# Embedding products spread between the gate's tiles, their weights in memory of their own

### What is the reference?

```python
        f = jnp.square(jax.nn.relu(h @ w_up[i])) @ w_down[i]
        x = x + rms_norm(f, g_post_mlp[i])

        ple_gate = jax.nn.sigmoid(rms_norm(x, g_ple[i]) @ w_ple_gate[i])
        x = x + ple_gate * (p[i] @ w_ple_proj[i])
...
    h = rms_norm_2(x, norm_g)
    proj = h @ w_in
```

### What does the change do?

The 16 embedding tiles no longer stand ahead of the gate's: five stand behind gate tile 0, six behind gate tile 1, five behind gate tile 2 of half 0. A residual tile hangs at every second embedding tile. The embedding's weights are split into high and low parts during the last two MLP tiles, into memory of their own, and no longer take part in the rotation of weight pieces. Two early gate tiles are evicted to a separate buffer. Embedding-stage squares go to a second accumulator. The sums move: to gate (0,0), gate (0,3), gate (1,3) (as before) and in2 (0,4); normalizations and gatings follow them.

```diff
--- before.py
+++ after.py
@@ -270,9 +270,9 @@
 
 
 
-    def __init__(self, k, filled, of_tile, places=4, turned=0):
-
-        self.k, self.base, self.filled, self.places, self.turned = k, len(k.piece_used), filled, places, turned
+    def __init__(self, k, filled, of_tile, places=4):
+
+        self.k, self.base, self.filled, self.places, self.turned = k, len(k.piece_used), filled, places, 0
         self.what, self.last = [], {}
         index = {}
         self.of_tile = []
@@ -815,38 +815,42 @@
     }
     stages = [("mix", 0), ("wo", 0), ("mix", 1), ("wo", 1), ("mlp", 0), ("mlp", 1), ("pp", 0), ("pp", 1),
               ("gate", 0), ("gate", 1), ("in2", 0), ("in2", 1)]
-    plan = [(st, h, i, s, m) for st, h in stages for i, (s, m) in enumerate(parts[st])]
+    in_stage = {(st, h): [(st, h, i, s, m) for i, (s, m) in enumerate(parts[st])] for st, h in stages}
+    pps, gate0 = in_stage["pp", 0] + in_stage["pp", 1], in_stage["gate", 0]
+    plan = [x for stage in stages[:6] for x in in_stage[stage]]
+    plan += gate0[0:1] + pps[0:5] + gate0[1:2] + pps[5:11] + gate0[2:3] + pps[11:16] + gate0[3:]
+    plan += [x for stage in stages[9:] for x in in_stage[stage]]
     at = {(st, h, s, m): n for n, (st, h, _, s, m) in enumerate(plan)}
 
 
-    sum_at = [("mix", 1, 2), ("wo", 1, 3), ("mlp", 0, 1), ("mlp", 0, 10), ("mlp", 1, 1), ("mlp", 1, 10), ("pp", 0, 1),
-              ("gate", 0, 1), ("gate", 1, 3), ("in2", 0, 2)]
-    sum_of = {place: acc2 if n == 2 else acc for n, place in enumerate(sum_at)}
-    summed = [("mix", 1, 0), ("wo", 1, 2), ("mlp", 0, 0), ("mlp", 0, 9), ("mlp", 1, 0), ("mlp", 1, 9), ("pp", 0, 0),
-              ("pp", 1, 1), ("gate", 1, 3), ("in2", 0, 2)]
-
-
-    residual_at = {("wo", 1, 0): (0, "g_post_mix", (6,)), ("wo", 1, 1): (0, "g_post_mix", (7,)),
-                   ("pp", 1, 0): (1, "g_post_mlp", (7,))}
+    sum_at = [("mix", 1, 2), ("wo", 1, 3), ("mlp", 0, 1), ("mlp", 0, 10), ("mlp", 1, 1), ("mlp", 1, 10), ("gate", 0, 0),
+              ("gate", 0, 3), ("gate", 1, 3), ("in2", 0, 4)]
+    sum_of = {place: acc2 if n in (2, 7) else acc for n, place in enumerate(sum_at)}
+    summed = [("mix", 1, 0), ("wo", 1, 2), ("mlp", 0, 0), ("mlp", 0, 9), ("mlp", 1, 0), ("mlp", 1, 9), ("gate", 0, 0),
+              ("gate", 0, 3), ("gate", 1, 3), ("in2", 0, 4)]
+
+
+    residual_at = {("wo", 1, 0): (0, "g_post_mix", (6,)), ("wo", 1, 1): (0, "g_post_mix", (7,))}
     normed_at = {("wo", 1, 3): (0, "g_pre_mlp", (0, 1)), ("wo", 1, 4): (0, "g_pre_mlp", (2, 3)),
                  ("wo", 1, 5): (0, "g_pre_mlp", (4, 5)), ("wo", 1, 6): (0, "g_pre_mlp", (6, 7)),
-                 ("gate", 0, 1): (1, "g_ple", (0, 1, 2)), ("gate", 0, 2): (1, "g_ple", (3, 4, 5)),
-                 ("gate", 0, 3): (1, "g_ple", (6, 7)),
+                 ("gate", 0, 4): (1, "g_ple", (0,)), ("gate", 0, 5): (1, "g_ple", (1, 2, 3)),
+                 ("gate", 0, 6): (1, "g_ple", (4, 5)), ("gate", 0, 7): (1, "g_ple", (6, 7)),
                  ("gate", 1, 3): (0, "norm_g_2", (0, 1, 2)), ("gate", 1, 4): (0, "norm_g_2", (3, 4)),
                  ("gate", 1, 5): (0, "norm_g_2", (5, 6, 7))}
     for t in range(6):
         residual_at["mix", 1, 2 * t + 2] = (0, "g_post_mix", (t,))
-    for t in range(7):
-        residual_at["pp", 0, t + 1] = (1, "g_post_mlp", (t,))
+    for t in range(KT):
+        residual_at[pps[2 * t + 1][:3]] = (1, "g_post_mlp", (t,))
     for t in range(KT):
         residual_at["mlp", 0, t + 1] = (1, "g_post_mix", (t,))
         normed_at["mlp", 0, t + 10] = (1, "g_pre_mlp", (t,))
         residual_at["mlp", 1, t + 1] = (0, "g_post_mlp", (t,))
         normed_at["mlp", 1, t + 10] = (0, "g_ple", (t,))
-        normed_at["in2", 0, t + 2] = (1, "norm_g_2", (t,))
-    gated_at = {("gate", 0, m + 3): ((0, m),) for m in range(5)} | {("gate", 1, m): ((0, m + 5),) for m in range(3)}
-    gated_at |= {("gate", 1, 4): ((1, 0),), ("gate", 1, 5): ((1, 1),), ("gate", 1, 6): ((1, 2),),
-                 ("gate", 1, 7): ((1, 3), (1, 4)), ("in2", 0, 0): ((1, 5), (1, 6)), ("in2", 0, 1): ((1, 7),)}
+        normed_at["in2", 0, t + 4] = (1, "norm_g_2", (t,))
+    gated_at = {("gate", 0, m + 2): ((0, m),) for m in range(3)}
+    gated_at |= {("gate", 1, 0): ((0, 3), (0, 4)), ("gate", 1, 1): ((0, 5), (0, 6)), ("gate", 1, 2): ((0, 7),)}
+    gated_at |= {("gate", 1, 6): ((1, 0),), ("gate", 1, 7): ((1, 1), (1, 2)), ("in2", 0, 0): ((1, 3), (1, 4)),
+                 ("in2", 0, 1): ((1, 5),), ("in2", 0, 2): ((1, 6),), ("in2", 0, 3): ((1, 7),)}
 
 
     squares_at = {}
@@ -858,7 +862,7 @@
             tiles_here.append((f[:, m % 8], m % 8, acc, True))
         if (st, h, i) in residual_at:
             half, _, ts = residual_at[st, h, i]
-            tiles_here += [(k.xT[:, t, cols(half)], t, acc, True) for t in ts]
+            tiles_here += [(k.xT[:, t, cols(half)], t, acc2 if s == "pp" else acc, True) for t in ts]
         tiles_here += [(k.xT[:, t, cols(half)], t, acc, True) for half, t in gated_at.get((st, h, i), ())]
         squares_at[st, h, i] = tiles_here
 
@@ -888,12 +892,19 @@
     def split_of(st, h, s, m):
         if s == "vsvw":
             return [(unit(st, h, s, m) + i // 2, i % 2) for i in range(3)]
-        return [(unit(st, h, s, m), i) for i in ((0, 1) if s == "pp" else (m % 2,))]
+        return [] if s == "pp" else [(unit(st, h, s, m), m % 2)]
 
     pieces = Pieces(k, tiles.filled, [split_of(st, h, s, m) for st, h, _, s, m in plan])
     for n, (st, h, _, s, m) in enumerate(plan):
         for one, _ in split_of(st, h, s, m):
             k.used[one] = (tiles.filled, n + 1)
+    pp_hi, pp_lo = k.data_part(16384, 2, SLOT // 2), k.data_part(18432, 2, SLOT // 2)
+    early_sigmoid = k.data(20992, 2, HALF)
+
+    def sigmoid_at(h, m):
+
+        return early_sigmoid[:, m] if h == 0 and m < 2 else f[:, m]
+
     ss_ready, ss_done = k.sem("st_ss_ready"), k.sem("st_ss_done")
     root_done, root_used = k.sem("st_root_done"), k.sem("st_root_used")
     h_ready, mix_sum, mix_ready, ff_ready = k.sem("st_h_ready"), k.sem("mix_sum"), k.sem("mix_ready"), k.sem("ff_ready")
@@ -902,11 +913,13 @@
     gates_in, p_in = k.gates_in, k.sem("p_in")
     k.p_in = p_in
     k.x_kept, k.spilled, k.rope_in = k.sem("x_kept"), k.sem("spilled"), k.sem("rope_in")
-    h_index = {("mlp", 0): 0, ("mlp", 1): KT, ("gate", 0): 2 * KT, "pp": 3 * KT, ("gate", 1): 3 * KT + 2,
-               ("in2", 0): 4 * KT + 2, ("in2", 1): 5 * KT + 2}
+    h_index = {("mlp", 0): 0, ("mlp", 1): KT, ("gate", 0): 2 * KT, "pp": 3 * KT, ("gate", 1): 3 * KT + 4,
+               ("in2", 0): 4 * KT + 4, ("in2", 1): 5 * KT + 4}
+    k.used[START["pp"]] = (h_ready, h_index["pp"] + 4)
+    pp_whole = k.slot(START["pp"]).rearrange("p (i c) -> p i c", i=2)
     pT = io["pT"].rearrange("(t p) s -> p t s", p=P)
     x_at = [(slice(None), slice(4 * i, 4 * i + 4)) for i in range(2)]
-    branch_hi, mix_cast, ff_hi, p_cast, h_hi = {}, {}, {}, {}, {}
+    branch_hi, mix_cast, ff_hi, p_cast, pp_cast, h_hi = {}, {}, {}, {}, {}, {}
 
     with nc.Block() as block:
 
@@ -928,9 +941,10 @@
             sums = 0
             for n, (st, h, i, s, m) in enumerate(plan):
                 tiles.may_fill(pe, n)
-                pieces.ready(pe, n)
                 here = pieces.of_tile[n]
-                hi, lo = pieces.hi(here[0]), pieces.lo(here[0])
+                if s != "pp":
+                    pieces.ready(pe, n)
+                    hi, lo = pieces.hi(here[0]), pieces.lo(here[0])
                 pairs = []
                 for t in range({"mix": 4, "pp": 2}.get(st, KT)):
                     w = slice(t * P, (t + 1) * P)
@@ -951,10 +965,10 @@
                             wait = (ff_ready, 32 * h + m + t + 1)
                     elif s == "pp":
                         x = (p_hi[:, t, cols(h)], p_lo[:, t, cols(h)])
-                        hi, lo = pieces.hi(here[t]), pieces.lo(here[t])
+                        hi, lo = pp_hi[:, t], pp_lo[:, t]
                         w = slice(m * P, (m + 1) * P)
                         if (h, m) == (0, 0):
-                            wait = (h_ready, h_index["pp"] + t + 1)
+                            wait = (h_ready, h_index["pp"] + 4)
                     else:
                         x = (H[h][:, t], H[h][:, KT + t])
                         if i == 0:
@@ -1036,10 +1050,11 @@
                 elif s == "pp":
                     tiles.read(a.copy(pp_out[h][:, m], tile), n)
                 elif s == "gate":
-                    a.wait_ge(f_used, 24 + m + 1)
+                    if h or m >= 2:
+                        a.wait_ge(f_used, 24 + m + 1)
                     if h:
                         a.wait_ge(x_new, updated[0, m])
-                    tiles.read(a.activation(f[:, m], tile, ACT.Sigmoid), n)
+                    tiles.read(a.activation(sigmoid_at(h, m), tile, ACT.Sigmoid), n)
                 elif s in ("q2", "kv2"):
                     a.wait_ge(x_new, updated[1, 2 * m + h])
                     if s == "q2":
@@ -1054,6 +1069,9 @@
```

(14 more changed lines are left out.)

### What did one profiled run look like?

The page is one execution under the profiler, slowest core; times in us unless marked ns, Lnnn a source line. Parts: engine busy times, 40 slices in busy tenths (PEclk is TensorE's granted clock), DMA queues, the critical chain, the costliest instruction groups (busy, mean ns, idle before and its releaser), DMA issues. The chain is left out here.

```text
span 2784.0 us, 43704 instructions
## 1 busy us (share of the span) xinstructions
PE 2639.0 (95%) x18134; PEld 2077.3 (75%) x18134; DVE 1431.7 (51%) x2287; ACT 1040.5 (37%) x1909; POOL 398.8 (14%) x351
## 2 busy tenths in 40 slices
PE   7999999999899999999999898989998999899988
PEld 4887777778678888888888677766776677788866
DVE  6355443435666333464334665345566546556765
ACT  2142223323344433354333444324444545344321
POOL 3311111100000000000000000111111100456554
PEclk9999999999999999999999999989999999999989
DMA  3200111134322222222223124431011242100032
GB/s 147 87 31 31 46 50 65 65 125 178 124 76 91 98 100 91 91 91 105 92 91 107 61 90 165 174 121 46 28 46 43 84 178 99 40 19 18 3 126 101
DMA packets 45940, 238.36 MB, mean 86 GB/s; under 512 B 4272, under 2 KB 4400, under 8 KB 24240
## 3 DMA queue, kind: packets, MB, share of 16 engines
q1 hardware_dynamic: 37968, 209.35, 21.0%
q10 hardware_dynamic: 7776, 26.22, 2.4%
HBM read 205.40 MB, written 30.15 MB: 85 GB/s over the span
## 5 line engine op out<-in xcount | busy, mean ns | idle before, releaser
L355 PE MATMUL ps<-parts,parts 128*128 128x512 f32 (+2 forms) x7896 | 1810.9, 390 | 42.4 <-DVE parts L676 13.0
L355 PEld LDWEIGHTS ps<-parts,parts 128*128 128x128 f32 x7896 | 1448.7, 189 | 397.3 <-issue 31.0
L336 DVE TENSOR_TENSOR parts<-ring,parts 128x1024 fp32r<-128x1024 f32 x242 | 299.4, 1241 | 275.5 <-ACT parts L320 274.7
L320 ACT CAST parts<-ring 128x1024 fp32r<-128x1024 f32 x242 | 251.5, 1043 | 192.4 <-PE ps L355 137.3
L336 POOL TENSOR_TENSOR parts<-ring,parts 128x1024 fp32r<-128x1024 f32 x64 | 158.9, 2488 | 476.6 <-DVE parts L320 476.6
L1854 POOL TENSOR_TENSOR phase_data<-phase_data,stream 128x512 f32<-128x512 f32 x12 | 16.9, 1405 | 1269.9 <-PE ps L1393 1269.9
L714 DVE TENSOR_TENSOR_SCAN stream<-stream 128x513 f32<-128x513 f32 (+3 forms) x96 | 93.6, 975 | 194.9 <-ACT stream L623 194.6
L1100 DVE TENSOR_TENSOR parts<-phase_data,parts 128x512 fp32r<-128x512 f32 (+1 forms) x110 | 77.0, 700 | 181.4 <-ACT parts L1035 169.6
L1579 ACT ACTIVATE stream<-stream,phase_data 128x640 f32<-128x640 f32 (+7 forms) x128 | 93.5, 731 | 105.0 <-DVE phase_data L1782 104.5
L320 DVE CAST parts<-ring 128x1024 fp32r<-128x1024 f32 x64 | 57.0, 902 | 77.6 <-PE ps L355 66.1
L1160 DVE TENSOR_TENSOR phase_data<-phase_data,ps 128x512 f32<-128x512 f32 x48 | 33.0, 688 | 119.4 <-PE ps L355 119.4
(11 more groups left out here) (318 smaller groups left out, 3000.3 us busy)
## 6 DMA issues: line engine op xcount, KB each, us to landing
ring<-in_weights SPq DMA_DIRECT2D x159, 1024.0 KB, 4.9
raw_keep<-phase_scratch SPq DMA_DIRECT2D x21, 256.0 KB, 2.1
normed<-gates_keep ACTq DMA_DIRECT2D x1, 4096.0 KB, 14.2
stream<-in_xT ACTq DMA_DIRECT2D x2, 2048.0 KB, 9.4
x_keep<-stream ACTq DMA_DIRECT2D x1, 4096.0 KB, 13.8
h_keep<-parts SPq DMA_DIRECT2D x1, 4096.0 KB, 17.8
parts<-h_keep SPq DMA_DIRECT2D x1, 4096.0 KB, 15.3
out_T<-stream SPq DMA_DIRECT2D x16, 256.0 KB, 2.1
```

What stands on the lines that cost most here:

```text
L320: cast(self.hi(p), self.whole(p)).then_inc(self.k.hi_ready, 1)
L336: g.tensor_tensor(self.lo(p), self.whole(p), self.hi(p).bitcast(F32), ALU.subtract).then_inc(self.k.lo_ready, 1)
L355: last = pe.matmul(out, a, b, start=i == 0 and a is ah and b is bh, stop=i == len(pairs) - 1 and a is al)
```

### What were the times without the change?

| | |
|---|---|
| median of three runs | 2783.19 us |
| the profiled execution | 2785.84 us, its span 2784.0 us |
| mean granted TensorE clock | 0.981 |
| TensorE busy | 2639.0 us, 95% |
| VectorE busy | 1431.7 us, 51% |
| ScalarE busy | 1040.5 us, 37% |
| a run of products without a wait (from 1489.82) | 184 matmuls in 42.82 us |
| one reciprocal of 128 by 512 on VectorE | 3.35 us |
| embedding, gate and in2 tiles of half 0 | from 1531 to about 1730 us of the span |

### What did the forecast say?

TensorE was taken to bound the stretch, losing time only waiting for VectorE and ScalarE. Terms: 9.5 + 3.7 - 1.2 - 1 - 1.5 = 9.5 us out of 2783.2, giving 2773.7 us, range 2768 to 2781.

### What happened to the run time?

Change in run time: -0.17%.

The changed kernel takes 2780.78 us (median of 20 runs, 2775.61 to 2790.14) beside 2785.69 us for the kernel before (20 runs, 2781.94 to 2790.82): a ratio of 0.9983, interval 0.9976 to 0.9990. It is 4.9 us faster (2.8 to 6.7 us by that interval); 9.5 us had been forecast. The profiled execution took 2780.89 us, its span 2779.1 us beside 2784.0.

A forecast was written before the change was run, and what follows sets the result against it.

The forecast's parts named there:

- first sum and the embedding tiles: Embedding stretch: of 10.2 us waiting for the sum of squares and evictions at eight tiles, 9.5 us saved.
- sum at gate (0,3), or input of gate (1,0): Half 0's gate tile 3: 1 us lost for the sum of squares after it.
- sum at gate (1,3): Gating doubled at gate (1,0) and (1,1) makes ScalarE about 1.2 us later: wait 4.4 us instead of 3.23.
- last sum: Moved two tiles later; ScalarE catches up some 4 us, so about 6 us of the 9.71 us wait remain: 3.7 saved.
- late input or weights in the second layer's projections: Start of the second half's projections: normalized input ready two tiles later, 1 to 2 us lost.
- The first gate tile hides the sum: First gate tile, 24 products, 5.6 us: hides the sum and part of the 3.35 us reciprocal.
- The strongest case against the change: Second and later normalizations leave VectorE behind; TensorE waits some 6 us at each following half, giving 2785 us.
- The half clock stays.: Behind the sums that waited 3.23 and 9.71 us: two products still take 2.07 us instead of 1.13.

### Why was the prediction right in its direction and wrong in its size?

Tiles are named by their half of the tokens and their place in it: gate (1,3) is tile 3 of half 1. The forecast was 9.5 us faster (2773.7 us from 2783.2); measured were 4.9 us, 2780.78 us beside 2785.69. The main cause of the gain is what had been named: in the kernel before, TensorE waited about 8.6 us behind eight embedding tiles, one residual's round to each; with two tiles to a residual these waits are gone. The shortfall has two causes. The change made three waits elsewhere, 3.66, 3.01 and 3.45 us, that had been put at about 3 us together. And the slower clock that followed them, a term that had been put at nothing, is the largest single miss. With the three waits taken away together (a weight split held back, one normalization earlier, a store later) the changed kernel took 2773.42 us, 7.4 us less.

From the end of the MLP to the attention phase, in us saved (negative: lost):

| | forecast | in the traces |
|---|---|---|
| first sum and the embedding tiles | 9.5 | 6.5 |
| sum at gate (0,3), or input of gate (1,0) | -1 | -3.0 |
| sum at gate (1,3) | -1.2 | 1.8 |
| last sum | 3.7 | 5.3 |
| late input or weights in the second layer's projections | -1.5 | -3.45 |
| TensorE's busy time for the same products | 0 | -3.5 |
| in all | 9.5 | 3.7 |

- **"The first gate tile hides the sum", with 0.5 to 1 us left of 10.2.** This is the first step that failed. The sum waited 3.66 us behind a 5.6 us tile, although its last square was ready at 1531.1 us and TensorE came to it only at 1534.95. I counted products of TensorE and not what stands ahead of the sum in the order of the other two engines: without the embedding's pieces ScalarE reached for one more weight block and waited 3.38 us for its transfer, and VectorE behind it. With that split held back by one tile the sum did not wait at all and the kernel took 2777.16 us, 3.6 us less (95% interval 1.1 to 6.8). The Trainium skill, page "PSUM — Partial Sum Buffer", section "Engine vs sequencer instructions", says that the queues of ScalarE and VectorE are strictly first in, first out; this trace agrees, with the add of that last square at 1537.82 us, behind the split and its low parts.

- **The normalization of half 1.** I had put 1 us at the sum behind gate tile (0,3) and nothing at gate (1,0). The sum did not wait; gate (1,0) waited 3.01 us for its input. With the normalization one to two tiles earlier that wait went, but the next sum waited 4.26 us instead of 1.42, and the kernel took 2778.72 us, 2.1 us less (0.1 to 4.4). TensorE came to that sum 4.6 us sooner, ScalarE's eviction before it only 2.4 us sooner, so most of the wait changed places. The strongest case against the change, some 6 us of wait at each following half for a late normalization, came true in part: 3.01 us at the first half, none at the second.

- **The sum at gate (1,3), forecast to wait 4.4 us.** It waited 1.42 us, and that is no merit of its own: TensorE had lost 3.01 us just before, which let ScalarE catch up. Without that loss, with the normalization earlier, it was 4.26 us, close to the forecast.

- **The last sum, forecast to wait 6 instead of 9.71 us, and 1 to 2 us lost at the second half's start.** The sum waited 4.37 us, better than forecast, and for the reason given: the eviction just before the last gating (in2 tile (0,1) before, (0,3) now) started 2.05 us after TensorE was done in the kernel before (1679.94) and 2.48 us before that point in the changed one (1680.48), so ScalarE had caught up 4.5 us. From there to the sum it took 6.85 us instead of 7.66. (That eviction was not the last one, as the forecast called it; one more follows at 1685.53.) The loss came earlier than at the second half's start, where there was no wait, and from another resource: 3.45 us at in2 tile (0,8) for a weight block that needed 12.0 us instead of 4.8, because the 4 MB store of x had been issued 2.5 us before it. In the kernel before the same block came 8.6 us behind the store, took 7.4 us, and TensorE, still delayed by its 9.71 us wait, did not need it yet. With the store two tiles later the block landed in 4.8 us, but the next one was late: 2779.52 us, 1.3 us less, which is not clear of noise. The Trainium skill, page "DMA: Bandwidth & Descriptors", section "Issuing engines are not separate DMA queues", says that transfers started by the scalar and the sync engine run on the same 16 DMA engines and interleave; the trace agrees, with 12.0 us for a block beside the store and 4.8 us without.

- **"The half clock stays."** This is the other step that failed. It went at the sum at gate (1,3), whose two products took 1.12 us instead of 2.08, and stayed at the last sum, but it came new in three places. Behind the waits of 3.66, 3.01, 4.37 and 3.45 us the granted clock, as a share of 2.4 GHz, over ten microseconds was 0.83, 0.83, 0.70 and 0.71; in the kernel before it fell behind two waits, to 0.60 over 3.6 us after 3.23 us and to 0.86 over ten after 9.71 us. From the end of the MLP to the attention phase the same products kept TensorE busy 277.75 us instead of 274.28, 3.5 us more. That took back about half of the 7.2 us of waiting that was won (1.58 + 8.6 + 3.23 + 9.71 = 23.1 us before, 3.66 + 3.01 + 1.42 + 4.37 + 3.45 = 15.9 us after), so that the attention phase begins 3.7 us earlier. The clock itself cost more than the 3.5 us: eight embedding tiles had taken 1.65 to 1.67 us of busy time each, beside 1.40 us at the 0.23 us of a product in an unbroken run, about 2.1 us in all, and the change saved this too (an estimate from these rows; the forecast had counted only their idle time). Some 1.2 us more were gained behind the attention phase's start in the profiled runs, where the change does nothing; no run here says whether that is more than chance.

By halves: up to the sum at gate (1,3) I had 7.3 us and the trace shows 4.7; behind it I had 2.2 us and the trace shows a loss of 1.0. With the move of the last sum undone (the sum, its gatings and normalization and the store of x at their places of the kernel before), the kernel took 2781.56 us (ratio to the kernel before 0.9984, 0.9972 to 0.9997) beside 0.9983 with it. No gain from that move can be seen, so the measured gain comes from the embedding tiles and what goes with them. No run here separates the new order of the embedding tiles from their weights' own memory; that the order removed the eight waits is read from the traces, the waits being gone, and was not tested by undoing it alone.

### What carries over to other kernels?

When engines walk one list in order, price a moved sum by everything that stands ahead of it in the queues of the engines that feed it, above all a look-ahead that may wait for a transfer; a tile of TensorE's work hides it only if that queue is free. Where a wait is removed, look at which transfers TensorE will now meet earlier: the store that was harmless behind a 9.71 us wait cost 3.45 us once the wait was 4.37. Several short waits can cost more than a long one, since each may bring its own stretch at half clock: in the profiled runs, waits of 4.37 and 3.45 us left the stretch behind the sum at gate (1,3) at 153.0 us, one of 10.17 us in their place at 151.2, though the medians of these two kernels are the same. So count waits as well as their sum.

### What did the runs show of the hardware that was not expected?

Short waits, too, were followed by a granted clock below 1.00 (its two levels are 1.2 and 2.4 GHz; 0.83 over ten microseconds is a mean of both), and not each time. Windows of ten microseconds in the changed kernel, from gate (1,0), after a wait of 3.01 us, and from the first sum, after 3.66 us (the granted clock is the last number but two):

```profile
1610.40:1620.40 10.00, 9.97 (x36) 7.94 (x37) 7.45 (x10) 4.75 (x7) 0.00 (x0) 0.83 0.05 7
1538.60:1548.60 10.00, 9.99 (x35) 7.77 (x36) 7.19 (x6) 5.45 (x8) 0.00 (x0) 0.83 0.00 0
```

behind its last sum, after 4.37 us, and at in2 (0,8), after 3.45 us:

```profile
1687.30:1697.30 10.00, 9.97 (x29) 7.31 (x30) 5.94 (x4) 2.36 (x3) 0.00 (x0) 0.70 0.25 106
1711.30:1721.30 10.00, 9.93 (x57) 9.96 (x58) 5.88 (x8) 5.74 (x11) 0.00 (x0) 0.71 0.08 34
```

in the kernel before, after 3.23 us and after 9.71 us:

```profile
1636.40:1640.00 3.60, 3.58 (x8) 2.22 (x9) 0.74 (x1) 0.69 (x1) 0.00 (x0) 0.60 0.26 107
1687.60:1697.60 10.00, 10.00 (x36) 7.42 (x37) 6.20 (x5) 2.26 (x3) 0.00 (x0) 0.86 0.09 14
```

and in the kernel with the move of the last sum undone, after a wait of 3.60 us at the first sum:

```profile
1539.60:1549.60 10.00, 9.94 (x42) 7.87 (x43) 7.13 (x6) 5.41 (x8) 0.00 (x0) 1.00 0.00 0
```

The first sum's place, after nearly the same wait (3.66 and 3.60 us), ran 35 or 42 products in 10 us: about 1.6 us of difference with nothing changed there. The granted clock was 0.83 in the kernel with the store moved as well, after 3.56 us. In the kernel with the weight split held back it was the other way about: 1.00 over ten microseconds after 3.02 us at gate (1,0), but 0.83 after the shorter waits of 2.92 us at the next sum and 2.79 us at the last. The shortest wait with a slower clock behind it was 2.41 us, with the store moved (0.83). In the kernel before, the waits of 1.58 us and of 1.1 us at every tile left the clock at 1.00 between 1534 and 1550 us.
